# Squares added on VectorE ahead of the norm's sum, and two score pairs in one visit of TensorE

**Profile.** One profiled execution on the slowest core, in us unless ns is written; L12 is line 12 of the kernel. 1 busy time (PEld: TensorE's weight loads), 2 busy tenths in 40 slices (PEclk: granted clock), 3 DMA queues, 4 the chain that ended last, 5 costly groups with the idle time before them and its releaser, 6 DMA issues.

```text
span 1880.1 us, 37393 instructions; the slowest of 8 cores (1872.9 to 1880.1 us)
## 1 busy us (share of the span) xinstructions
PE 1840.3 (98%) x11830; PEld 1059.9 (56%) x11830; DVE 1366.8 (73%) x2556; ACT 893.5 (48%) x1523; POOL 176.9 (9%) x167
## 2 busy tenths in 40 slices
PE   6999999999999999999998999999999999999999
PEld 4665555555555555555554755555575555555555
DVE  4877777775786949495976876777669686859594
ACT  3554453443462626262644634535436363636362
POOL 3211101012200000000103110110121000000000
PEclk9999999999999999999999999999999999999999
DMA  9962312319993030302964423123299811111102
GB/s 190 174 121 69 102 51 78 99 17 192 186 187 116 1 115 1 115 1 75 182 135 87 84 71 115 35 89 92 57 189 194 163 56 54 55 55 55 54 19 59
DMA packets 134285, 178.06 MB, mean 95 GB/s; under 512 B 36944, under 2 KB 103760, under 8 KB 134096
## 3 DMA queue, kind: packets, MB, share of 16 engines
q0 software_dynamic: 32000, 63.68, 21.4%
q1 hardware_dynamic: 100800, 111.30, 20.2%
q10 hardware_dynamic: 1296, 0.69, 0.1%
HBM read 197.88 MB, written 34.64 MB: 124 GB/s over the span
## 4 chain that ended last, share of the span: by engine, by line
PE 93%; DMA 3%; DVE 1%; issue 1%; ACT 1%; SPq 0%; DVEq 0%; POOL 0%; ACTq 0%; POOLq 0%
PE ps L655 34%; PE ps L668 17%; PE ps L606 16%; PE ps L640 6%; PE ps L624 6%; PE ps L475 3%; PE ps L462 3%; PE ps L489 2%; PE ps L443 2%; PE ps L592 2%; DMA Wq<-wq 1%; PE ps L512 1%; DMA xna<-xw 1%; PE ps L526 1%; DMA qk<-qkn 1%
## 5 line engine op out<-in xcount | busy, mean ns | idle before, releaser
L655 PE MATMUL ps<-hF,Wup 128*128 128x438 bf16 (+3 forms) x3520 | 648.3, 342 | 0.0
L1825 DVE SCALAR_TENSOR_TENSOR acc<-ps,vecs_s,acc 128x436 f32<-128x436 f32 (+3 forms) x880 | 530.1, 650 | 45.8 <-ACT acc L1274 43.7
L1274 ACT ACTIVATE acc<-ps,vecs_s 128x436 f32<-128x436 f32 (+3 forms) x440 | 308.7, 703 | 444.3 <-PE ps L655 438.3
L655 PEld LDWEIGHTS ps<-hF,Wup 128*128 128x128 bf16 x3520 | 341.3, 97 | 293.2
L606 PE MATMUL ps<-hM,Wgp 128*128 128x384 bf16 (+3 forms) x2304 | 389.0, 313 | 1.0 <-ACT th L1264 1.0
L668 PE MATMUL ps<-gT,Wdn 128*128 128x436 bf16 (+3 forms) x1760 | 318.6, 341 | 0.0
L606 PEld LDWEIGHTS ps<-hM,Wgp 128*128 128x128 bf16 x2304 | 221.9, 98 | 122.0 <-issue 4.8
L668 PEld LDWEIGHTS ps<-gT,Wdn 128*128 128x128 bf16 x1760 | 170.0, 97 | 144.1 <-issue 0.5
L1793 DVE SCALAR_TENSOR_TENSOR th<-th,ps 128x384 f32<-128x384 f32 (+3 forms) x288 | 148.8, 518 | 113.7 <-PE ps L624 102.6
L1264 ACT ACTIVATE th<-ps 128x384 f32<-128x384 f32 (+3 forms) x288 | 132.1, 464 | 170.5 <-PE ps L606 133.1
L1843 DVE TENSOR_TENSOR xf<-ps,xf 128x436 f32<-128x436 f32 (+3 forms) x80 | 47.6, 596 | 162.3 <-PE ps L668 162.3
(11 more groups left out here) (146 smaller groups left out, 1533.6 us busy)
## 6 DMA issues: line engine op xcount, KB each, us to landing
Wup<-wup POOLq DMA_DIRECT2D x44, 512.0 KB, 27.9
Wgp<-wgp POOLq DMA_DIRECT2D x16, 1024.0 KB, 26.0
x<-xr SPq DMA_DIRECT2D x72, 192.0 KB, 2.1
Wdn<-wdn POOLq DMA_DIRECT2D x16, 704.0 KB, 60.9
xr<-xw SPq DMA_DIRECT2D x40, 192.0 KB, 3.9
xf<-x SPq DMA_DIRECT2D x32, 218.0 KB, 3.1
x<-xf SPq DMA_DIRECT2D x32, 218.0 KB, 2.4
xf<-x SPq DMA_DIRECT2D x32, 205.0 KB, 3.7
```

Source lines behind the costliest of these rows:

```text
L655: i = t.matmul(ps[:, b, 0:w], lhsT=m.Wup[j][:, gv, kc, :], rhs=m.hF[:, kc, 0:w], start=(kc == 0), stop=(kc == 7))
L1274: a.activation(out=m.acc[:, v % 3, gv, 0:w], in_=ps[:, (2 * v + gv) % 5, 2:2 + w], func=AF.Identity, scale=m.vecs[:, l, 62 + ch * 3 + 2:62 ...
L1825: v.scalar_tensor_tensor(out=acc, in0=ps[:, (2 * q + gv) % 5, k:k + w], scalar=m.vecs[:, l, 62 + ch * 3 + k:62 + ch * 3 + k + 1], in1=acc, ...
```

**Starting point.**

| | before |
|---|---|
| median of 3 executions | 1881.57 us (1881.12 to 2052.28) |
| the profiled execution | 1881.16 us |
| its span on the slowest core | 1880.1 us |
| TensorE (PE) busy | 1840.3 us, 98% |
| VectorE (DVE) busy | 1366.8 us, 73% |
| ScalarE (ACT) busy | 893.5 us, 48% |
| share of TensorE in the chain that ended last | 93% |
| granted TensorE clock, mean by core | 0.996 to 0.998 |

**Computes.**

```python
def rms_norm(x, g):
    xf = x.astype(jnp.float32)
    y = xf * lax.rsqrt(jnp.mean(xf * xf, axis=-1, keepdims=True) + EPS)
    return (y * g.astype(jnp.float32)).astype(x.dtype)

    for l in range(DEPTH):
        h = rms_norm(x, norm1[l])
        z = h @ w_in[l]
        x_pool, q, k, v, u_s, v_s, gates = jnp.split(z, splits, axis=-1)
        y_a = pool_mixer(x_pool, w_pool[l], pool_scale[l]) @ w_proj_a[l]
        y_b = swa_attention(q, k, v, sinks[l]) @ w_proj_b[l]   # q, k normed and rotated; window 128
        y_c = spatial_gating(u_s, v_s, w_s[l], b_s[l], sgu_v_norm[l]) @ w_proj_c[l]
        merged = g[:, :, 0] * y_a + g[:, :, 1] * y_b + g[:, :, 2] * y_c
        x = x + merged @ w_out[l]
        h = rms_norm(x, norm2[l])
        up = causal_dwconv(h @ w_up[l], conv_w[l], conv_b[l])
        gate, val = jnp.split(up, 2, axis=-1)
        x = x + (jax.nn.silu(gate) * val) @ w_down[l]
```

**Change tried.** In the norms that `folded` names, VectorE adds four slots of squares into one, twice a norm, and TensorE sums two slots in place of eight; a semaphore `v_sq` counts the additions. In a block of tiles 2 to 5 of a layer both pairs of score matmuls stand together in TensorE's program, the second into banks 2 and 3, and their exponentials stand together (or nearly so) in ScalarE's. The order of the other work in a steady tile, of the transposing DMAs and of two loads is moved to suit.

```diff
+def folded(n):
+    return n % 11 == 0 and n > 0 or n % 11 in (3, 4, 5) or n % 11 >= NMT
+def score_bank(l, o, kb):
+    return 2 if kb and by_dma(l, o) else 4
...
+    def half_norm(n, h, b):
+        x, sq, rs, w, g = m.norm(n)
+        if h == 0:
+            take(b)
+        t.wait_ge(m.v_sq, folds_before(n) + 2 * h + 2)
+        t.matmul(ps[:, b, 0:w], lhsT=m.ones[:], rhs=sq[:, 0, 0:w], start=(h == 0), stop=(h == 1)).then_inc(m.t_mn, 1)
...
     def scores(l, o, kb):
-        take(4, 5)
+        b = score_bank(l, o, kb)
+        take(b, b + 1)
...
@@ TensorE, steady tile
+        gate(l, tau, 7)
         blk(scores, 0, 0)
-        blk(kv, 2)
-        gate(l, tau, 7)
+        blk(scores, 0, 1)
         branch(l, tau, 6)
-        blk(scores, 0, 1)
-        blk(q, 2)
         gate(l, tau, 8)
         branch(l, tau, 7)
-        blk(pv, 0)
+        blk(kv, 2)
+        blk(q, 2)
         gate(l, tau, 9)
         branch(l, tau, 8)
         gate(l, tau, 10)
+        blk(pv, 0)
...
         gate(l, tau, 13)
+        blk(scores, 1, 0)
+        blk(scores, 1, 1)
         branch(l, tau, 12)
...
         gate(l, tau, 20)
+        blk(scores, 2, 0)
+        blk(scores, 2, 1)
         branch(l, tau, 19)
...
         gate(l, tau, 23)
+        nrm(0)
         branch(l, tau, 22)
-        nrm(3, 6)
         branch(l, tau, 23)
         blk(pv, 2)
         pool_map(l, tau + 1, 0, 3)
-        nrm(6, 8)
         wout(l, tau, 0)
         wout(l, tau, 1)
+        nrm(1)
...
@@ TensorE, last mixing tile
-            if p in (3, 5, 7, 9):
-                norm(n_ffn(l, 0), p - 3, p - 1, 2)
+            if p in (8, 12):
+                half_norm(n_ffn(l, 0), (p - 8) // 4, 2)
@@ TensorE, FFN tile
-                if 13 <= j < 21 and (f + 1 < NFT or l == 0):
-                    norm(n_ffn(l, f + 1), j - 13, j - 12, 5)
+                if j in (18, 21) and (f + 1 < NFT or l == 0):
+                    half_norm(n_ffn(l, f + 1), (j - 18) // 3, 5)
...
@@ ScalarE, steady tile
-        blk(exp, 0, 0)
         gate(l, tau, 6)
         gate(l, tau, 7)
+        blk(exp, 0, 0)
         blk(exp, 0, 1)
...
@@ VectorE
+    def fold(n, h):
+        x, sq, rs, w, g = m.norm(n)
+        k = folds_before(n) + 2 * h
+        v.wait_ge(m.a_mn, 8 * n + 4 * h + 4)
+        v.tensor_tensor(out=sq[:, 0:2, 0:w], in0=sq[:, 0:2, 0:w], in1=sq[:, 2:4, 0:w], op=ALU.add).then_inc(m.v_sq, 1)
+        v.wait_ge(m.v_sq, k + 1)
+        v.tensor_tensor(out=sq[:, 0, 0:w], in0=sq[:, 0, 0:w], in1=sq[:, 1, 0:w], op=ALU.add).then_inc(m.v_sq, 1)
...
@@ VectorE, FFN tile
             for j in range(NJ):
+                if j in (16, 20) and (f + 1 < NFT or l == 0):
+                    fold(n_ffn(l, f + 1), (j - 16) // 4)
                 tap(l, f, j, 0, 1)
```

More of the change, by code:

```diff
@@ L330, in __init__ @@
         self.v_wo = sem("v_wout")
+        self.v_sq = sem("v_squares_added")
         self.v_cv = sem("v_conv")
@@ L380, in wout_bank, with sums_before, folds_before @@
     return (6, 7, 0, 1)[c % 4] if tau == 0 else (6, 0, 7, 1)[c % 4]
+def folded(n):
+    return n % 11 == 0 and n > 0 or n % 11 in (3, 4, 5) or n % 11 >= NMT
+def sums_before(n):
+    return sum(2 if folded(q) else 8 for q in range(n))
+def folds_before(n):
+    return sum(4 for q in range(n) if folded(q))
 def by_dma(l, o):
     return tile_of(l, o) >= 2
+def score_bank(l, o, kb):
+    return 2 if kb and by_dma(l, o) else 4
 def turned(J):
@@ L443, in norm @@
             t.matmul(ps[:, b, 0:w], lhsT=m.ones[:], rhs=sq[:, c % 4, 0:w], start=(c == 0), stop=(c == 7)).then_inc(m.t_mn, 1)
+        held[b] = ((m.a_rs, 2 * n + 1),)
+    def half_norm(n, h, b):
[4 more added lines that the diff above has]
+        t.matmul(ps[:, b, 0:w], lhsT=m.ones[:], rhs=sq[:, 0, 0:w], start=(h == 0), stop=(h == 1)).then_inc(m.t_mn, 1)
         held[b] = ((m.a_rs, 2 * n + 1),)
@@ L511, in scores @@
             r = slice(grp * 64, (grp + 1) * 64)
-            i = t.matmul(ps[:, 4 + grp, :].rearrange("p (a b) -> p a b", a=4)[:, :, 128 - w:128], lhsT=m.qk2[r, (J - 1 + kb) % 2, 512:640],
+            i = t.matmul(ps[:, b + grp, :].rearrange("p (a b) -> p a b", a=4)[:, :, 128 - w:128], lhsT=m.qk2[r, (J - 1 + kb) % 2, 512:640],
                          rhs=m.qk2[r, J % 2, 0:512].rearrange("p (a b) -> p a b", a=4)[:, :, 128 - w:128], start=True, stop=True)
         i.then_inc(m.t_s, 1)
-        held[4] = held[5] = ((m.a_ex, 2 * Q + kb + 1),)
+        held[b] = held[b + 1] = ((m.a_ex, 2 * Q + kb + 1),)
     def pv(l, o):
@@ L833, in blk, with nrm @@
                 f(l, nxt[k], *a)
-        def nrm(c0, c1):
+        def nrm(h):
             if tau + 2 < NMT:
-                norm(n_mix(l, tau + 2), c0, c1, 2)
+                half_norm(n_mix(l, tau + 2), h, 2)
         if tau > 1:
@@ L877, in tile @@
         gate(l, tau, 12)
-        blk(scores, 1, 0)
         branch(l, tau, 11)
         gate(l, tau, 13)
+        blk(scores, 1, 0)
+        blk(scores, 1, 1)
         branch(l, tau, 12)
-        blk(scores, 1, 1)
+        gate(l, tau, 14)
+        branch(l, tau, 13)
         u(l, tau + 1, 0)
-        gate(l, tau, 14)
+        gate(l, tau, 15)
         pooled(l, tau + 1)
         u(l, tau + 1, 1)
-        branch(l, tau, 13)
-        blk(pv, 1)
-        gate(l, tau, 15)
         branch(l, tau, 14)
@@ L892, in tile @@
         branch(l, tau, 15)
+        blk(pv, 1)
         gate(l, tau, 17)
@@ L895, in tile @@
         gate(l, tau, 18)
-        blk(scores, 2, 0)
         branch(l, tau, 17)
@@ L900, in tile @@
         gate(l, tau, 20)
+        blk(scores, 2, 0)
+        blk(scores, 2, 1)
         branch(l, tau, 19)
-        blk(scores, 2, 1)
         gate(l, tau, 21)
@@ L905, in tile @@
         gate(l, tau, 22)
-        nrm(0, 3)
         branch(l, tau, 21)
         gate(l, tau, 23)
+        nrm(0)
         branch(l, tau, 22)
-        nrm(3, 6)
         branch(l, tau, 23)
@@ L954, in passage @@
         down(0, NFT - 1, 1, 19, NJ)
-        down(0, NFT - 1, 2, 0, 11)
+        down(0, NFT - 1, 2, 0, NJ)
         norm(n_mix(1, 1), 0, 2, 1)
-        down(0, NFT - 1, 2, 11, NJ)
         kv(1, 0)
@@ L1127, in squares @@
         x, sq, rs, w, g = m.norm(n)
-        l, k = n // 11, n % 11
+        l = n // 11
         for c in range(c0, c1):
-            if k == 0:
+            if n % 11 == 0:
                 a.wait_ge(m.d_x0[c // 2], 16 * (l + 1))
@@ L1133, in squares @@
                 a.wait_ge(m.d_xn[n % 2][c // 3 if c < 3 else 1], loads(n))
-            if 8 * n + c >= 4:
-                a.wait_ge(m.t_mn, 8 * n + c - 3)
-            a.activation(out=sq[:, c % 4, 0:w], in_=x[:, c, 0:w], func=AF.Square).then_inc(m.a_mn, 1)
+            k = sums_before(n)
+            if folded(n):
+                slot = (c + 1) % 4
+                if c < 4:
+                    a.wait_ge(m.t_mn, k)
+                elif c < 7:
+                    a.wait_ge(m.v_sq, folds_before(n) + 2)
+                else:
+                    a.wait_ge(m.t_mn, k + 1)
+            else:
+                slot = c % 4
+                if c >= 4 or (n and not folded(n - 1)):
+                    a.wait_ge(m.t_mn, k + c - 3)
+                elif n:
+                    a.wait_ge(m.t_mn, k)
+            a.activation(out=sq[:, slot, 0:w], in_=x[:, c, 0:w], func=AF.Square).then_inc(m.a_mn, 1)
     def loads(n):
@@ L1143, in log @@
         x, sq, rs, w, g = m.norm(n)
-        a.wait_ge(m.t_mn, 8 * n + 8)
+        a.wait_ge(m.t_mn, sums_before(n + 1))
         if n:
@@ L1213, in exp @@
         a.activation(out=m.ex[:, 2 * kb:2 * kb + 2, :].rearrange("p g (a b) -> p (g a) b", a=4)[:, :, 128 - w:128],
-                     in_=ps[:, 4:6, :].rearrange("p g (a b) -> p (g a) b", a=4)[:, :, 128 - w:128], func=AF.Exp, scale=0.125).then_inc(m.a_ex, 1)
+                     in_=ps[:, b:b + 2, :].rearrange("p g (a b) -> p (g a) b", a=4)[:, :, 128 - w:128], func=AF.Exp, scale=0.125).then_inc(m.a_ex, 1)
     def at(l, o):
@@ L1433, in tile @@
         gate(l, tau, 5)
-        blk(exp, 0, 0)
         gate(l, tau, 6)
         gate(l, tau, 7)
+        blk(exp, 0, 0)
         blk(exp, 0, 1)
+        gate(l, tau, 8)
         blk(vgate_copy, 2)
-        gate(l, tau, 8)
         blk(v_copy, 2)
+        gate(l, tau, 9)
         blk(squares_qk, 2)
-        gate(l, tau, 9)
         gate(l, tau, 10)
         gate(l, tau, 11)
+        gate(l, tau, 12)
+        gate(l, tau, 13)
         blk(exp, 1, 0)
-        gate(l, tau, 12)
         blk(exp, 1, 1)
-        gate(l, tau, 13)
         gate(l, tau, 14)
+        gate(l, tau, 15)
         pooled(l, tau + 1)
@@ L1457, in tile @@
         gate(l, tau, 18)
-        blk(exp, 2, 0)
-        gate(l, tau, 19)
         a.wait_ge(m.v_vr, NMT * l + tau + 2)
         nrm(squares, 0, 2)
+        gate(l, tau, 19)
         gate(l, tau, 20)
+        blk(exp, 2, 0)
         nrm(squares, 2, 3)
+        blk(exp, 2, 1)
         gate(l, tau, 21)
-        blk(exp, 2, 1)
         nrm(squares, 3, 6)
         gate(l, tau, 22)
+        nrm(squares, 6, 7)
         gate(l, tau, 23)
-        nrm(squares, 6, 8)
```

(64 more changed lines are left out.)

**Estimate beforehand.** The prediction took TensorE to bound the kernel where the change acts. Norm matmuls 17.8 plus score pairs 4.6 less 2.0 for new waits gave 20.4 us off 1881.6, so 1861 us, range 1851 to 1872.

**After the run.** The kernel now needs 1.9% more time.

The changed kernel takes 1916.3 us (median of 4 executions, 1915.2 to 1916.9), against 1881.5 us. The ratio is 1.0187 with a 95% interval of 1.0169 to 1.0204: slower by 35 us, where 20 us less had been forecast. Executions in which the cores of one die ran at a lower clock than the others are left out of the times and ratios from here on.

What follows compares the result with a forecast made beforehand.

Steps and rivals of the forecast that it cites:

- A norm's matmul of 438 columns: Norms on TensorE: 0.187 us for each matmul taken away, 30 of them at this width, within 17.8 us for all 102.
- The second pair of scores in one visit: Score matmuls on TensorE: a second pair in the same visit saves about 0.2 us, 4.6 us for 23 blocks.
- The additions: Four a norm on VectorE: 0.9 us for each half, some 30 us in all, which VectorE should absorb.
- The way named for the slower side: Each of 23 blocks holds two gate banks for both exponentials: 47 us against 22 gained, giving 1906 us; slower by over 2%: 0.04.
- what leaves TensorE's stream should leave the time: First step: TensorE, busy 66.00 of 66.00 us in the first FFN tile's up phase, binds, so removed matmul time is saved.
- 2 us for new waits: Allowance taken off the savings, as two exponentials of 1.02 us now stand in a row between gates.
- six mixing norms, two first FFN norms and 23 blocks: Parts of the predicted savings: norm matmuls taken away in these norms, plus 4.6 us for the blocks' paired scores.
- 22.4 us of expected savings: On TensorE: 17.8 us from 102 norm matmuls taken away plus 4.6 us from paired scores, before the allowance for waits.

**Why the prediction was wrong.**

**The main cause.** The changed kernel is slower because in seven of the eight steady mixing tiles TensorE stands still for 3 us, waiting for the second block's transposed q and k, and its clock is at half for about 7 us from shortly before the wait ends. In the eighth it waits 2.2 us and the clock stays up. The q and k are ready 12.7 us before their DMA is issued (242.06 and 254.73 us in one tile): SyncE issues in order, and the DMA stands behind that of the first block's attention, whose product the change had moved later on TensorE and on VectorE. With nothing changed but these two DMAs' order the kernel took 1871.2 us in place of 1916.3, and both the waits and the slow stretches were gone.

**How the 45 us divide.** Between the profiled spans of these two kernels, 1915.8 and 1870.0 us, lie 45.8 us. The listed waits for q and k are 23.1 us, the gap that opened between the two score pairs 3.6 - 1.3 = 2.3 us, and the rest, 20.4 us, is put down to the slow clock. TensorE's own times say nearly the same: it was idle for 73.2 and 46.8 us, which is 26.4 us, and busy for 1842.6 and 1823.2 us, which is 19.4. In windows of 1 us the clock's shortfall was 27.3 us against 3.4, that is 23.9 us more in seven stretches, of which part fell on time in which TensorE stood still anyway. That the clock is a cost of its own and no mere sign of idling was shown by filling the wait: with 3.2 us of idle matmuls in each steady tile the changed kernel took 1899.6 us and the clock stayed at 0.996 or more.

**What the prediction had right.** A norm's matmul of 438 columns was priced at 0.187 us, and the norms that are summed within the FFN stages (those of FFN tiles 2 to 5 of both layers, and the second layer's first) made 9.7 us of the sum. With the two DMAs put right, the FFN stages became shorter by 5.4 us in the first layer and 4.2 us in the second. The second pair of scores in one visit was to save 0.2 us, and it does, 0.84 to 0.64 us. The additions were estimated at 30 us on VectorE and took 32.0 (the sum of their groups by form in the trace), and in the up phase VectorE absorbed them. The way named for the slower side, the exponentials' pair holding the gate banks for 47 us, did not come about: all waits of TensorE's gates for ScalarE are 6.9 us. The slow side came by another road.

**The step that failed.** It was the first one: "what leaves TensorE's stream should leave the time", with "I allow 2 us for new waits". It rested on an FFN stage in which TensorE was busy for 66.00 of 66.00 us. That says nothing on the mixing tiles, where the change also moved the attention product. There the question to ask of each moved instruction is who waits for it, and by which queue. It would have taken three rows of the trace of before: SyncE issued the attention's transpose at 242.31 us and the next block's q and k at 243.65, landing 2.6 us later, and TensorE used them at 247.15. That is a slack of 0.9 us. Counted from the tile's start, VectorE's end of the attention moved later by 5.9 us and the place of those scores by only 2.2. The change rewrites SyncE's program and keeps that order, the attention's transpose ahead of the second block's q and k.

**The smaller miss.** Even with the DMA put right the kernel took 1871.2 us and not the forecast 1861. From the start of the second mixing tile to the FFN the first layer took 351.0 us (351.1 before), and from the second layer's first gate product to its FFN 404.0 us (403.8 before): nothing is left there of the 12.7 us that the sum had for six mixing norms, two first FFN norms and 23 blocks. Two causes can be read in the traces, and the kernel before with the additions alone, at 1874.2 us, shows the second without the first. First, ScalarE's copy of the third block's values waits 4.75 us for the first block's attention product, which now comes later; the gate behind it is late, and TensorE waits for its bank (0.58 us at one place; all waits of gates grew from 1.0 to 6.9 us). Second, the norm's matmuls had been work between the last gates and the output product; with them gone TensorE arrives before the merging on VectorE is done (listed waits of the output product: 1.3 us before, 5.0 us with the DMA put right), or before the additions. The listed waits undercount the gaps, for the modelled tail of the matmul ahead counts as busy. So the term that was mis-sized is the 2 us for new waits: against the 22.4 us of expected savings it comes to about 12 us with the DMA put right (22.4 - 10.4 gained), and to 57 as the kernel stands (22.4 + 34.8 lost). That the two causes make up the 12, and how they divide them, wasn't measured.

**The clock.** The granted clock took two values around each wait, 1.00 and 0.50. The Trainium skill, "TensorE: Matmul & The Clock Gate", section "What's actually happening", says that the gate which follows TensorE's activity takes just two ratios, 4 of 8 and 8 of 8 pulses; the windows of 1 us agree, and what lies between is a window that holds the step. The same page, section "HAM oscillation — how this bites in real kernels", tells of a kernel in which a wait for a DMA in every round of the loop sends the clock down in every round. Here the slowest core agrees at seven of its eight waits. Not every core does: core 6 had the same eight waits, 23.8 us together and up to 4.0 us long, but the clock fell at only four of them, twice for 3.4 us and twice for 6.8, and its span is 1902.0 us, 13.8 less than the slowest core's. Its shortfall is 13.6 us against 27.3, with 3.4 in each at the head of the second layer's mixing.

**What to carry to other kernels.**

An in-order DMA queue is an engine like the others: before an instruction is moved, look at which DMA waits for its output, what stands behind that DMA, and how much slack that has in the timeline. A wait of TensorE of 3 us that recurs cost about twice its length here where the clock fell with it, so a loss that is double the listed waits points at the granted clock. And matmuls that are taken away may have covered a latency: their price comes off the time only where the next matmul's inputs are early, as in the FFN here and not ahead of the output product.

**What the runs showed of the hardware.**

- At a standstill of about 3 us the granted clock fell to 0.50 for 6.8 us, seven times on the slowest core. In the shown tile it fell at about 256.9 us, 2.4 us after TensorE's last matmul had ended and while it was still waiting, and came back to 1.00 at about 263.7 us although TensorE had been busy again since 257.5.
- The same wait didn't always have this effect. Of the eight waits for q and k in the changed kernel seven took the clock down on cores 0, 1, 2, 3, 5 and 7, five on core 4 and four on core 6. The eighth wait, 2.0 to 2.4 us long (1.3 on core 6), did so on no core. With VectorE's part of the attention moved earlier, waits of 2.3 and 1.9 us took it down on the slowest core, and one of 1.8 us did not.
- The slow stretches differ in length too: at the wait that ended at 251.6 us on core 6 it lasted 3.4 us, in the same tile on core 5 6.8.
- The slowest core of every run, before included, has one more slow stretch of 6.8 us at the head of the second layer's mixing, where TensorE waits several times in a row (before 0.9, 0.6, 1.1 and 2.1 us between 1020 and 1026 us; the clock fell at about 1025.1).
- In seven steady tiles of the changed kernel, and in the shown tiles with the wait filled or shortened, the second score pair started 0.26 to 0.63 us late, put down to "issue", so the profile shows nothing that it waits for. With q and k early, and also behind the wait of 2.2 us at 1381 us, the four matmuls ran in one group. What holds it wasn't found.
- The two additions of a half norm took 608 and 388 ns at 876 and 438 bf16 elements a partition, where a product of f32 operands with 436 elements takes 604 ns.
